# Half of the last conditioning products moved from the recurrence's features to the linear attention's

## What was changed

`rwkv_features` now does the first 8 units of the last layer's matrix, two for each tile, not 16. The other 8 units are loaded, multiplied, copied and stored in `gla_features`: two buffers, the PSUM tiles of the first two gate products used again, loads issued by SyncE between the stores of the features, and on VectorE a copy of one unit's rows before and of one after each job's outputs. `middle` turns the first three of the six rows of the last layer; the other three are loaded and turned in `gla_tail`, where two VectorE additions put them in place. The read-out's spatial weights are loaded ahead of `v` under a semaphore of their own, their bias behind `r`.

```diff
 def rwkv_features(...)
-    UNITS, NT = 4, TOK // P
+    UNITS, NT = 2, TOK // P
-    MN = 6 * D // (UNITS * TILES)
+    MN = MOD_UNIT        # 384
 def gla_features(..., beside)
+    MN, UNITS = MOD_UNIT, 6 * D // MOD_UNIT - u0      # u0 = 8
+    MG = MN // MOD_GROUPS
+        wbuf = several("wmod", [P, KD, MN], 2)
+        mod_row = several("mod_row", [P, MG], 2)
             @block.sync
+                def weights(u):
+                    if u >= 2:
+                        sp.wait_ge(S["mod_p"], u - 1)
+                    sp.dma_start(wbuf[u % 2][:], w_mod[:, :, (u0 + u) * MN:(u0 + u + 1) * MN]).then_inc(S[f"w_in{u % 2}"], 16)
+
+                weights(0)
+                weights(1)
                 for i, (m, d) in enumerate(jobs):
+                    for u in range(2 * i + 2, min(2 * i + 4, UNITS)):
+                        weights(u)
                     sp.wait_ge(S["ready"], i + 1)
             @block.tensor
+                for u in range(UNITS):
+                    pe.wait_ge(S["w_in%d" % (u % 2)], 16 * (u // 2 + 1))
+                    if u < 2:
+                        pe.wait_ge(S["low_c"], u + 1)
+                        pe.wait_ge(S["mag_c"], u + 1)
+                    else:
+                        pe.wait_ge(S["mod_c"], u - 1)
+                    for n in range(KD):
+                        for j in range(MOD_GROUPS):
+                            mm = nc.tensor.matmul(zp[u % 2][32 * j:32 * j + 32, 0:MG], cond[:, n, :], wbuf[u % 2][:, n, j * MG:(j + 1) * MG],
+                                                  start=(n == 0), stop=(n == KD - 1))
+                    mm.then_inc(S["mod_p"], 1)
             @block.vector
+                def take_rows(u):
+                    dve.wait_ge(S["mod_p"], u + 1)
+                    if u >= 2:
+                        dve.wait_ge(S["mod_stored%d" % (u % 2)], 16 * MOD_GROUPS * (u // 2))
+                    V.tensor_copy(mod_row[u % 2][:], zp[u % 2][:, 0:MG]).then_inc(S["mod_c"], 1)
...
+                    take_rows(2 * i)
                     if i >= 1:
                         outputs(i - 1)
+                    take_rows(2 * i + 1)
                 outputs(N - 1)
 def gla_tail(..., columns)
             @block.sync
+                sp.dma_start(w[:], spatial_w.rearrange("g t s -> t g s")).then_inc(S["w_in"], 16)
                 for g in range(G):
                     sp.dma_start(v[:, g, :], ...)
-                sp.dma_start(w[:], spatial_w.rearrange("g t s -> t g s")).then_inc(S["w_in"], 16)
-                sp.dma_start(bias[:], ...).then_inc(S["w_in"], 16)
...
+                sp.dma_start(bias[:], ...).then_inc(S["bias_in"], 16)
+                for b in range(2):
+                    sp.dma_start(mod[b * NM:(b + 1) * NM, :], mod_rows[b, n0 * P:6 * D].rearrange("(n p) -> n p", p=P)).then_inc(S["mod_in"], 16)
             @block.tensor
-                pe.wait_ge(S["w_in"], 32)
+                pe.wait_ge(S["w_in"], 16)
...
+                pe.wait_ge(S["mod_in"], 32)
+                nc.tensor.transpose(turned_ps[:, 0:2 * NM], mod[0:2 * NM, :], ident[0:2 * NM, 0:2 * NM]).then_inc(S["mod_p"], 1)
             @block.vector
-                dve.wait_ge(S["w_in"], 32)
+                dve.wait_ge(S["mod_p"], 1)
+                for b in range(2):
+                    V.tensor_tensor(modT[:, n0:6 * KD, b], turned_ps[:, b * NM:(b + 1) * NM], b_cols[:, n0:6 * KD], ALU.add)
+                dve.wait_ge(S["bias_in"], 16)
```

More of the change, by code:

```diff
@@ L829, in _ @@
             def _(sp):
-                for i, (t, _, _, n0) in enumerate(jobs):
-                    n = 6 * KD - n0
+                for i, (t, _, _, n0, n1) in enumerate(jobs):
+                    n = n1 - n0
                     for b in range(2):
-                        sp.dma_start(rows[i][b * n:(b + 1) * n, :], t[b, n0 * P:6 * D].rearrange("(n p) -> n p", p=P)).then_inc(rows_in, 16)
+                        sp.dma_start(rows[i][b * n:(b + 1) * n, :], t[b, n0 * P:n1 * P].rearrange("(n p) -> n p", p=P)).then_inc(rows_in, 16)
                 for i in range(CTX // P):
@@ L856, in _ @@
                 pe.wait_ge(rows_in, 32 * len(jobs))
-                for i, (_, _, _, n0) in enumerate(jobs):
-                    n = 2 * (6 * KD - n0)
+                for i, (_, _, _, n0, n1) in enumerate(jobs):
+                    n = 2 * (n1 - n0)
                     nc.tensor.transpose(columns[i][:, 0:n], rows[i][0:n, :], ident[0:n, 0:n]).then_inc(columns_p, 1)
@@ L878, in _ @@
                 V.reciprocal(root[:], root[:]).then_inc(rstd_c, 1)
-                for i, (_, b_cols, modT, n0) in enumerate(jobs):
-                    n = 6 * KD - n0
+                for i, (_, b_cols, modT, n0, n1) in enumerate(jobs):
+                    n = n1 - n0
                     dve.wait_ge(columns_p, i + 1)
                     for b in range(2):
-                        V.tensor_tensor(modT[:, n0:6 * KD, b], columns[i][:, b * n:(b + 1) * n], b_cols[:, n0:6 * KD], ALU.add)
+                        V.tensor_tensor(modT[:, n0:n1, b], columns[i][:, b * n:(b + 1) * n], b_cols[:, n0:n1], ALU.add)
                 for n in range(2 * CTX // P):
@@ L1546 @@
 NCH = TOK // CH
+MOD_UNIT = 384
 def rwkv_features(nc, ident, mixed, w2, a2, g2, cols, block_ones, reset_table, arrays, dec, bonus, gate, beside):
@@ L1582, in rwkv_features @@
                    "bonus_summed", "tail_ready", "tail_stored", "w_loaded0", "w_loaded1", "mod_ready", "mod_copied", "mod_stored0",
-                   "mod_stored1", "mod_stored2", "mod_stored3") as (
+                   "mod_stored1") as (
                 block, lora_loaded, lora_ready, loaded0, loaded1, keys_loaded0, keys_loaded1, keys_loaded2, keys_loaded3, reset_loaded, kk_in, kk_squared,
@@ L2334, with gla_features @@
 AB_V, AB_LR, AB_Q, AB_R, AB_U, AB_G = 256, 768, 800, 1056, 1568, 2080
-def gla_features(nc, proj, gate_w, gate_b, reset_table, arrays, dec):
+def gla_features(nc, proj, gate_w, gate_b, reset_table, arrays, dec, beside):
     reset, reset_src = reset_table
@@ L2341, in gla_features @@
     N = len(jobs)
+    w_mod, cond, mod_rows, _, u0 = beside
+    w_mod = w_mod.rearrange("(k p) n -> p k n", p=P)
+    MN, UNITS = MOD_UNIT, 6 * D // MOD_UNIT - u0
+    MG = MN // MOD_GROUPS
     with ExitStack() as ctx:
@@ L2352, in gla_features @@
         outs, wc = several("o", [P, 3, TOK], 2), several("wc", [P, NCH], N)
+        wbuf = several("wmod", [P, KD, MN], 2)
+        mod_row = several("mod_row", [P, MG], 2)
         zp = [ps(f"z{i}", [P, 1024]) for i in range(N)]
         names = ["lr_in", "kq_in0", "kq_in1", "reset_in", "one_set", "z_p", "low_c", "mag_c", "exp_c", "ln_c", "log_c", "sum_c", "left_c",
-                 "sums_c", "exps_c", "ready", "stored0", "stored1"]
+                 "sums_c", "exps_c", "ready", "stored0", "stored1", "w_in0", "w_in1", "mod_p", "mod_c", "mod_stored0", "mod_stored1"]
         with stage(nc, *names) as (block, *sems):
@@ L2404, in _ @@
                     nc.scalar.activation(wc[i][:], last, ACT.Exp, scale=1.0 / 16).then_inc(S["exps_c"], 1)
+            @block.gpsimd
+            def _(pool):
+                for u in range(UNITS):
+                    pool.wait_ge(S["mod_c"], u + 1)
+                    for j in range(MOD_GROUPS):
+                        c0 = (u0 + u) * MN + j * MG
+                        pool.dma_start(mod_rows[:, c0:c0 + MG], mod_row[u % 2][32 * j:32 * j + 2, :]).then_inc(S[f"mod_stored{u % 2}"], 16)
+                for u in range(2):
+                    pool.wait_ge(S[f"mod_stored{u}"], 16 * MOD_GROUPS * UNITS // 2)
             @block.vector
@@ L2613, in _, with gla_tail @@
                     pool.wait_ge(stored[s], 16 * NCH)
-def gla_tail(nc, ident, ones, ys, gain, proj, spatial_w, spatial_b, v_gain, mix):
+def gla_tail(nc, ident, ones, ys, gain, proj, spatial_w, spatial_b, v_gain, mix, columns):
     G, NT = 4, TOK // P
+    mod_rows, b_cols, modT, n0 = columns
+    NM = 6 * KD - n0
     with ExitStack() as ctx:
@@ L2630, in gla_tail @@
         wide = [ps(f"wide{s}", [P, 1024]) for s in range(2)]
-        sums = ps("sums", [P, G, NT, 2])
+        sums, turned_ps = ps("sums", [P, G, NT, 2]), ps("turned_ps", [P, P])
+        mod = sb("mod", [P, P])
         names = [f"{n}_in{i}" for n in "vyru" for i in range(G)] + [
-            "w_in", "eps_set", "gelu_v", "w_turned", "w_kept", "turned", "reduced", "less_c", "centred_c", "var_c", "root_v", "rstd_v",
+            "w_in", "bias_in", "mod_in", "mod_p", "eps_set", "gelu_v", "w_turned", "w_kept", "turned", "reduced", "less_c", "centred_c", "var_c", "root_v", "rstd_v",
             "normed_c", "added_c", "squared_c", "summed_p", "root_y", "rstd_y", "spread_c", "back_p", "scaled_c", "silu_c", "out_c",
@@ L2640, in _ @@
             def _(sp):
+                sp.dma_start(w[:], spatial_w.rearrange("g t s -> t g s")).then_inc(S["w_in"], 16)
                 for g in range(G):
                     sp.dma_start(v[:, g, :], proj[AB_G + g * P:AB_G + (g + 1) * P, :]).then_inc(S[f"v_in{g}"], 16)
```

(12 more changed lines are left out.)

## What the kernel has to compute

```
sc = jax.nn.silu(c)
sc_ctx = jax.nn.silu(c_ctx)
for i in range(DEPTH):
    mx = jnp.split((sc @ mod_w[i] + mod_b[i])[:, None, :], N_MOD, axis=-1)
    mc = jnp.split(sc_ctx @ mod_w[i] + mod_b[i], N_MOD, axis=-1)
    hx = modulate_2(rms_norm_2(x, norm_g[i, 0]), mx[0], mx[1])
    ...
    x = x + mx[2] * yx
    x = x + mx[5] * swiglu_2(modulate_2(rms_norm_2(x, norm_g[i, 1]), mx[3], mx[4]), ffn_w_in[i], ffn_w_out[i])
```

## Where the time went without the edit

| | |
|---|---|
| time, median of 3 runs | 4969.69 us (4960.22 to 4970.28) |
| profiled execution | 4966.82 us, span 4965.0 us |
| TensorE busy | 4337.8 us (87%) |
| VectorE busy | 2267.7 us (46%) |
| ScalarE busy | 1468.5 us (30%) |
| DMA | 532.13 MB, mean 107 GB/s |

### Profiler output for the unedited kernel

The page is one execution under the profiler, slowest core; times in us unless marked ns, Lnnn a source line. Parts: engine busy times, 40 slices in busy tenths (PEclk is TensorE's granted clock), DMA queues, the critical chain, the costliest instruction groups (busy, mean ns, idle before and its releaser), DMA issues. The chain is left out here.

```text
span 4965.0 us, 85885 instructions
## 1 busy us (share of the span) xinstructions
PE 4337.8 (87%) x36008; PEld 3728.3 (75%) x36008; DVE 2267.7 (46%) x3574; ACT 1468.5 (30%) x2484; POOL 583.1 (12%) x750
## 2 busy tenths in 40 slices
PE   6697799999978669888997959699999995859999
PEld 5554588888854468877996849588888884558998
DVE  4454443335444634435444332443335853854443
ACT  2254321213234312213222222331213333633222
POOL 2011100001101422211001001000001112530000
PEclk8898999999998789989997965699999997869999
DMA  4446322222356822213332332422122344633332
GB/s 167 141 130 206 119 60 66 58 66 73 119 181 199 304 71 59 48 47 117 94 98 65 109 101 69 157 60 68 57 67 61 111 126 136 179 132 102 94 98 73
DMA packets 682739, 532.13 MB, mean 107 GB/s; under 512 B 129213, under 2 KB 605633, under 8 KB 682400
## 3 DMA queue, kind: packets, MB, share of 16 engines
q1 hardware_dynamic: 657712, 453.89, 30.4%
q0 software_dynamic: 24688, 73.30, 4.2%
HBM read 442.98 MB, written 84.11 MB: 106 GB/s over the span
## 5 line engine op out<-in xcount | busy, mean ns | idle before, releaser
L87 PE MATMUL acc<-h_hi,w_hi 128*128 128x258 f32 (+2 forms) x4416 | 1401.9, 317 | 44.5 <-DVE w_lo L450 32.5
L89 PE MATMUL acc<-h_hi,w_lo 128*128 128x258 f32 (+2 forms) x4416 | 1398.5, 317 | 0.0
L88 PE MATMUL acc<-h_lo,w_hi 128*128 128x258 f32 (+2 forms) x4416 | 1396.8, 316 | 0.0
L87 PEld LDWEIGHTS acc<-h_hi,w_hi 128*128 128x128 f32 x4416 | 832.9, 189 | 110.6 <-DVE w_lo L450 33.8
L88 PEld LDWEIGHTS acc<-h_lo,w_hi 128*128 128x128 f32 x4416 | 833.7, 189 | 60.6 <-issue 0.5
L89 PEld LDWEIGHTS acc<-h_hi,w_lo 128*128 128x128 f32 x4416 | 833.2, 189 | 59.0
L337 ACT CAST w_hi<-staged 128x1024 fp32r<-128x1024 f32 (+1 forms) x414 | 407.3, 1028 | 483.8 <-PE acc L89 388.2
L450 DVE TENSOR_TENSOR w_lo<-staged,w_hi 128x1024 fp32r<-128x1024 f32 (+1 forms) x414 | 487.2, 1215 | 131.7 <-ACT w_hi L337 129.0
L491 DVE COPY offset<-acc 128x2 f32<-128x2 f32 x276 | 43.7, 158 | 927.6 <-PE acc L89 924.6
L87 PE MATMUL acc<-hidden_hi,w_hi 128*128 128x512 f32 (+1 forms) x1200 | 419.8, 350 | 44.6 <-DVE hidden_lo L583 43.4
L88 PE MATMUL acc<-hidden_lo,w_hi 128*128 128x512 f32 (+1 forms) x1200 | 419.3, 349 | 0.0
(11 more groups left out here) (472 smaller groups left out, 6454.3 us busy)
## 6 DMA issues: line engine op xcount, KB each, us to landing
staged<-in_w_ffn_in SPq DMA_DIRECT2D x88, 512.0 KB, 4.7
staged<-in_ffn_w_in SPq DMA_DIRECT2D x88, 512.0 KB, 4.5
wmod<-in_w_mod SPq DMA_DIRECT2D x8, 3072.0 KB, 11.0
wmod<-in_mod_w SPq DMA_DIRECT2D x8, 3072.0 KB, 13.1
wmod<-in_mod_w SPq DMA_DIRECT2D x16, 1536.0 KB, 10.2
staged<-in_ssd_w_in SPq DMA_DIRECT2D x42, 512.0 KB, 4.4
rows<-acum SPq DMA_DIRECT2D x40, 512.0 KB, 5.5
wmod<-in_w_mod SPq DMA_DIRECT2D x8, 2048.0 KB, 8.6
```

Of the source, the lines that this page charges most:

```text
L87: nc.tensor.matmul(out, w[0], x[0], start=start, stop=False)
L88: nc.tensor.matmul(out, w[0], x[1], start=False, stop=False)
L89: return nc.tensor.matmul(out, w[1], x[0], start=False, stop=stop)
```

## Measured

About level: a run takes 0.26% more time than it did.

| | before | after |
|---|---|---|
| time, median of 20 runs | 4965.8 us | 4979.0 us |
| ratio, 95% interval | | 1.0026 (1.0020 to 1.0033) |
| profiled execution, span | 4965.0 us | 4981.8 us |
| DMA moved | 532.13 MB | 532.13 MB |

A forecast was written before the change was run, and what follows sets the result against it. The prediction took VectorE to carry both features stages, with the recurrence's also at the DMA limit. Recurrence -13 us, linear attention +20 us, read-out about -2 us and columns +0.4 us gave +5 us: 4975 us, between 4957 and 4993 us.

The forecast's parts named there:

- the recurrence's features 13 us shorter: Recurrence's features over four tiles: 16 us of waits and 2 us of copies gone, some 5 us back from TensorE's clock.
- the linear attention's features 20 us longer: Linear attention's features: 12.6 MB of added loads make the last outputs some 22 us later, little slack hides it: +20 us.
- the read-out some 2 us shorter: Read-out: turned weights no longer wait for their bias, a gain of about 2 us.
- four pairs of loads at 16 us each: Linear attention's features: four pairs of units, pairs 2 to 4 held back by SyncE's stores, 64 us from the first load.
- The strongest way to the other side: Loads near 325 GB/s, 11 us a pair; linear attention's features grow 8 us only, recurrence gains 18 us: 4957 us.
- 16 us of waits gone: Recurrence's tile ends: VectorE no longer waits for the last unit's products and the bonus product, 16 us over four tiles.
- 2 us of copies: Recurrence's features: two fewer VectorE copies of about 0.25 us in each of four tiles, 2 us.
- 5 us back through a lower TensorE clock: Recurrence's features: TensorE idles before the next tile's gates, its clock may be lower there, some 5 us lost.
- 0.4 us for the added columns: Read-out: the extra columns cost 0.4 us.

## Looking back

### Why the prediction was right

The forecast was 4975 us, from three terms: the recurrence's features 13 us shorter, the linear attention's features 20 us longer, the read-out some 2 us shorter, together 5 us longer. Measured were 4979.0 us against 4965.8 us, ratio 1.0026 (1.0020 to 1.0033), so 13 us longer. The mechanism was right, and each of the three terms came out within 3 us. That the time lies only 4 us from the forecast is in part luck: of the 13 us by which the kernel became slower the sum had 5, and the three runs that it started from had a median 4 us above that of the 20. Slower was only barely the likeliest case, with 0.40 against 0.39 for no change beyond 0.2%.

**The main cause.** The work moved from a stage that gave back 10.5 us to one that took 21.3 us more. With the recurrence's half of the change alone the kernel was some 5 us faster (ratio 0.9989, 0.9976 to 1.0002, so not quite clear of noise), with the linear attention's half alone 27 us slower (1.0055, 1.0038 to 1.0071). The linear attention's features grew from 52.2 to 73.5 us. With six of the eight moved loads left out, and every product, copy and row store kept, they took 54.9 us: the loads make 18.6 of the 21.3 us. Before, the DMA engines were busy for 0.36 of that 52 us stage, so 33 us were idle, and a part of those lies where no load can be hidden: after the change 3.6 us of the stage pass before the first load and 11 us behind the start of the last unit's products. The eight units are 12.6 MB, which at the 337 GB/s of a stretch with the DMA engines at 0.99 takes 37 us, and the last outputs and their store can only follow the last rows.

**Where the 18.6 us lie.** The forecast of +20 us came from four pairs of loads at 16 us each, 64 us in all, three of them held back by feature stores on SyncE, and from VectorE taking rows in order. The last outputs came 20.9 us later in the stage, where 22 us were forecast. But only the last two pairs stand behind a store in SyncE's order; the second is issued ahead of the first store, which the forecast overlooked. The first products of the four pairs began 10 us behind the first load and then 11, 17 and 16 us apart, and from the first load to the copy of the last rows 60 us passed, not 64. With units 4 to 7 each issued earlier among the stores the stage took 68.9 us: the order costs 4.5 us (too little to be told from the scatter in the whole time, 1.0022 against 1.0026). The two delays that the trace shows on SyncE sum to 8.5 us, but the loads that came earlier shared the DMA engines with the stores: the DMA work between the first load and the last unit was 49.4 us in either order. With these 49.4 us free of holes the stage would take 3.6 + 49.4 + 11 = 64 us, an estimate from the trace; so some 9 of the remaining 14 us are the DMA engines' rate. No run shows this by itself. A third buffer, and copies of the rows at another place in VectorE's order, weren't tried either.

The strongest way to the other side had 11 us for each pair and 8 us in all. Its 325 GB/s for loads alone came from a stretch that held stores too, and even with the loads issued earlier the stage was 16.7 us longer than before the change.

**The recurrence.** Forecast were 16 us of waits gone, 2 us of copies, 5 us back through a lower TensorE clock: 13 us net. The waits at the ends of the four tiles were 16.0 us in one trace of the kernel before and 13.4 us in another; they are gone, and the copies gave 1.7 us. The clock took back 5.4 us, 1.8 us in each of the three later tiles, as forecast. In the trace with 16.0 us the first tile's first scan came 1.9 us sooner than in the other one and in every trace after the change; that isn't the change's, and it offsets the larger waits. The stage was 10.5 us shorter than in the one trace and 10.4 us shorter than in the other. Against the second, the term for the waits was the one mis-sized, by 2.6 us. All four traces that had this half of the change and no other edit there agree within 0.2 us. That it is the clock was shown by products of the identity that kept TensorE busy between the tiles: the two gate products at the start of the next tile then took 1.5 us each again, not 2.9 and 2.8, and from them to VectorE's first scan 4.65 us passed instead of 6.43. The Trainium skill, "TensorE: Matmul & The Clock Gate", section "HAM oscillation — how this bites in real kernels", says that an idle TensorE falls back to 1.2 GHz and starts its next burst there; this trace agrees (6.7 us idle, then a granted clock of 0.50). The gap just before a burst doesn't decide alone: in the first tile, behind the same 1.4 us of idle time, the first of these gate products took 1.6 us in one of the eight traces and 2.9 us in the other seven.

**The read-out.** Forecast were 2 us less, for weights that needn't wait for their bias, and 0.4 us for the added columns. Its first reduction came 1.9 us earlier in the stage. The stage was 2.9 us shorter than in one trace of the kernel before and 1.3 us shorter than in another.

**What stays open.** The touched stages sum to +7.9 us, the measured difference is 13 us (10 to 16). Some 5 us are in no stage that the change touches. The same gap, 5 to 6 us between the ratio and the sum of the touched stages, is there with the recurrence's half alone, with the linear attention's half alone, with the loads issued earlier and with six loads left out; the kernel before, measured again, has none (-1 us). So it hardly is chance, although each interval is about as wide as the gap and these four share one set of runs of the kernel before. Where it lies is not known: two traces of the kernel before differ by 4.8 us in the attention of the first block and by 3.1 us in the recurrence's chunks, so single traces can't say.

### What to carry to other kernels

Before work is moved beside another stage, count that stage's idle DMA time in us, without its start and end where no load can be hidden, and set it against the bytes to come at the rate of the busiest stretch: a low average share says nothing of a stage of 50 us that has to take 37 us of loads. Count also what the giving stage can return: the waits on the path, less what an engine loses when it starts to idle between its bursts. Take both from more than one trace, since here the waits alone differed by 2.6 us between two traces of the same kernel. Loads that are issued in order behind stores of results wait for those results; put them ahead, and expect back only the holes, not the rate.

### What the runs showed of the hardware

A stage that no edit touched took longer behind added code. Three times 36 added products in the recurrence's features, finished before the next stage began, were followed by chunks of 467.8 us instead of 453.0, with TensorE's "issue" idle time at 41.6 instead of 34.0 us, half of the difference, and the granted clock between 0.92 and 1.00 in both. The four runs of that kernel took 4993 to 4998 us, so the loss is in each of them, though only one was profiled. In the other seven traces the chunks took 449.9 to 456.9 us with 33.0 to 37.9 us of such idle time, so a few us of this are scatter, and the 467.8 us stand well outside it. All "issue" idle time that the waits list for TensorE's products in the whole kernel lies in this stage, which runs a loop; the stages that stream the large matrices run loops too and list none, so a loop alone doesn't make it. The Trainium skill, "Runtime: NRT & Kernel Launch", section "Instruction fetch mechanics", says that a taken branch to instructions that are not at hand waits for their fetch. That would fit, but no run here shows that these waits are fetches.
